# Second pass's token tiles loaded from ScalarE's queue, and a small recurrence's transposes and factors one place later

## The chip, the cores and the metric

The kernel runs on one core of a Trainium2 chip. The metric is the time of one execution on the device, in microseconds, as the median of the runs. A core has five engines with instruction streams of their own: TensorE (PE in the profile; its weight loads are PEld), VectorE (DVE), ScalarE (ACT), GpSimd (POOL) and SyncE (SP), which here only issues transfers. ACT, too, has a queue of transfers (ACTq); SP's is SPq. An engine works through its stream in order and waits at semaphores, so whatever stands behind a waiting instruction waits as well.

## What is computed

One inference step of a hybrid decoder with one layer, for a prompt of 2048 tokens and for 8 sample rows (one new token each). All of it starts from one projection of the normalised input:

```
h = xn @ w_in                      # 1024 columns in, 10,760 out
fq, fk, fv, ff, fz, hq, hf, hi, hz, mq, mz, ga, gb, gm = split(h)
A) forgetting attention, 8 heads x 64: fq, fk, fv, log_sigmoid(ff + b)
B) gated recurrence (HGRN2), 4 heads, state 128x128:
       f = lb + (1 - lb) * sigmoid(hf);  k = 1 - f
       S = f * S + k v;   o = silu(hq) S
M) cross-attention into 256 memory tokens, 4 heads x 128
branches: (A * silu(fz)) @ w_pa, (rmsnorm(B) * silu(hz)) @ w_pb, (M * silu(mz)) @ w_pm
y = rmsnorm(x + (sigmoid(ga) A' + sigmoid(gb) B' + sigmoid(gm) M') @ w_o)
```

For the 8 sample rows, A attends over 2048 cached positions of each row, in pages of 128 (keys, then values), M over 256 cached ones, and B makes one step of the recurrence from a state of 4 x 128 x 128 in DRAM for each row.

## The kernel before, in words

Products are made of float32 parts (a high part and the small rest, three matmuls for one), so TensorE is busy nearly all the time. The program runs in stages: normalisation with the first columns of the projection, then the dense stage (`project_and_decode`, about 133 to 899 us of the profiled execution), then the prompt's recurrence, attention and memory attention with the rest of the projection as filling, then the merge.

The change lies in the dense stage. It projects seven groups of 512 columns (`fq`, `mq`, `hf`, `hq`, `hz`, `fz`, `mz`, in this order) in two passes: the first over token tiles 0 to 7, the second over tiles 8 to 15. A token tile in SBUF (`x_first`, called `x_both` in this function) is 128 partitions x 8 KB, 1 MB with its two parts; there is room for eight. The stage is a row of 112 places, numbered t = 0 to 111 (`TICKS`); group n = t // 8, unit u = t % 8. At each place TensorE makes one unit: 24 matmuls of 128x512, with the sample rows' 16 matmuls ahead where a group of the first pass begins. The seventh group (`mz`) is the first pass's last, t = 48 to 55, and the second pass begins with the same group, t = 56 to 63. So while TensorE works on t = 48 to 55, tile u can be overwritten as soon as unit u has been made, and it is read again at t = 56 + u (`pe.wait_ge(x_loaded[u], 16)`, L2215).

What each engine does at a place is written out by hand, by place numbers, and the engines meet only in semaphores:

- ACT evicts the unit from PSUM to one of four stages (`evict`, L2254) and issues the store of the unit before (`store`, L2260). For groups of kind silu, DVE multiplies in between (L2285), and the store waits for that.
- SP issues the loads of weights (`load_raw`, L2152), of states, of cached pages (`dc_slot`, L1565) and of query rows (`dc_q`, L1573). Before the change it also loads the second pass's tiles (L2162 to L2166), ahead of all else of its place.
- POOL splits weights into two parts (L2181, L2183) and multiplies three of four cached page pairs with the query (`dc_slot` <- `dc_slot`,`dc_q`, L1664).
- DVE multiplies the fourth pair and reduces all of them (L1671), which frees the slot for SP's next load. There are four slots. Two pairs or fewer are due at a place.

`RecurSample` (START = 32; r = t - 32) makes the sample rows' recurrence in the same places. SP loads the sample's sigmoid and silu rows at r = 0 (L1324, L1325); PE turns them with eight small transposes (L1361) at r = 1; DVE makes from them the factors q_t, f_t and k_t (L1397 to L1401, nine instructions linked one by one) at r = 2; row b's state is updated by DVE at r = 3 + 2b (L1407, L1409, L1412) and read by PE at r = 4 + 2b (L1370).

`SampleRows` takes each group's sample rows through SBUF on ACT's queue; for `mz`, the last, ACT issues the two loads of `sr_part` (L1248) at t = 52, and DVE adds them (L1263) at t = 53. The softmax over the cached positions has its steps at t = 48 to 55: DVE adds the bias at t = 52 (L1755), ACT takes exp (L1773), DVE sums at t = 53 (L1759), and PE multiplies the sums with ones at t = 54 (L1818).

Of the kernel before, what the change touches and what calls it, by code (L numbers as in the profile page):

```python
# [1274 lines left out]
class RecurSample:  # L1275
# [78 lines left out]

    def tensor(self, pe, t):
        r = t - self.START
        if r == 1:
            pe.wait_ge(self.loaded, 32)
            for n, src in enumerate((self.sg, self.q)):
                for h in range(HH):  # L1360
                    m = pe.transpose(self.turned[:, n, h, :], src[:, h * P:(h + 1) * P], self.core.ident[0:B, 0:B])  # L1361
            m.then_inc(self.turned_ready, 1)
# [16 lines left out]
    def vector(self, dve, t):  # L1379
# [9 lines left out]
        if t == 4:  # L1389
# [2 lines left out]
            link(dve.reciprocal(total[:], total[:]))  # L1392
            link(dve.tensor_tensor(core.bound[:], shifted[:, 0, :], total[:], ALU.mult))
            link(dve.tensor_scalar(core.rest[:], core.bound[:], -1.0, 1.0, ALU.mult, ALU.add))
        if r == 2:
            dve.wait_ge(self.turned_ready, 1)
            link(dve.tensor_copy(self.q_t[:], self.turned[:, 1]))  # L1397
            for h in range(HH):
                link(dve.tensor_scalar(self.f_t[:, h, :], self.turned[:, 0, h, :], core.rest[:, h:h + 1],
                                       core.bound[:, h:h + 1], ALU.mult, ALU.add))  # L1400
                link(dve.tensor_scalar(self.k_t[:, h, :], self.f_t[:, h, :], -1.0, 1.0, ALU.mult, ALU.add))  # L1401
            dve.sem_inc(self.factors, 1)
# [619 lines left out]
def project_and_decode(nc, core, block, x_both, xs_both, w_ring, w_in, groups, sample, spilled, rows, lb_param, state_in,  # L2022
# [45 lines left out]
    with ExitStack() as ctx:  # L2068
# [79 lines left out]
        def _(sp):  # L2148
# [8 lines left out]
            for t in range(TICKS):  # L2157
                if t < U:
                    sp.dma_start(spilled[t], x_both[:, t].bitcast(F32)).then_inc(x_spilled, 16)
                if (G - 1) * U <= t < G * U:  # L2160
                    u = t - (G - 1) * U
                    if u == 0:  # L2162
                        sp.wait_ge(x_spilled, 16 * U)
                    sp.wait_ge(out_ready, event_at[G - 1, u] + 1)
                    sp.dma_start(x_both[:, u].bitcast(F32), spilled[U + u]
                                 ).then_inc(x_loaded[u], 16)  # L2166
                forget.sync(sp, t)
                recur.sync(sp, t)
                decode.sync(sp, t)
# [73 lines left out]
        def _(act):  # L2243
# [13 lines left out]
            def store(e):  # L2257
                act.wait_ge(taken, e + 1)
                rows_ = 2 * B if events[e][1] is None else P
                act.dma_start(place_of(e), stage[e % STAGES][0:rows_, :]).then_inc(stored[e % STAGES], 16)  # L2260

            for t in range(TICKS):
                for e in events_at(t):
                    evict(e)
                    if e >= 1:
                        store(e - 1)
                sums.sync(act, t)
                sums.scalar(act, t)
                recur.scalar(act, t)
# [1218 lines left out]
```

## Time and profile before

| | us |
|---|---|
| median of 3 runs | 2878.96 (2876.47 to 2882.74) |
| span of the profiled execution, first to last instruction | 2869.5 |
| the profiled span is shorter than the median by | 9.5 |
| PE busy in it | 2740.8 (96%) |
| DVE / ACT / POOL busy | 1592.5 / 1029.6 / 750.9 |
| mean granted TensorE clock | 0.988 |

The profile comes from one execution. Busy times are sums over an engine; idle times are given with what ended them (the releaser). A matmul's own duration of some 390 ns overlaps its neighbours': at the full clock one starts every 0.23 us. The granted clock is given as a share of full speed.

### The profile page before, as it was taken

The page shows a single profiled execution, that of the slowest core. Times are in us where ns is not written, and L with a number is a line of the kernel's source. Part 1 is how long each engine was busy: PE and PEld are TensorE (multiplying, and loading weights), DVE is VectorE, ACT ScalarE, POOL GpSimd, SP SyncE. Part 2 cuts the span into 40 slices and gives each one's busy share as a digit, 9 for nine tenths or more (in the row PEclk, how much of TensorE's full clock was granted, in tenths as well). Part 3 has the DMA queues.
Part 4 walks back from the last instruction along what each step waited for, and adds up shares of the span by engine and source line. Part 5 has one row for each costly group of instructions (what it writes and reads, how often), then busy time and mean ns, then how long its engine had stood idle before and what let it go on. Part 6 is the DMA issues. An engine that isn't in the chain of part 4 may idle for free.

```text
span 2869.5 us, 38273 instructions
## 1 busy us (share of the span) xinstructions
PE 2740.8 (96%) x13712; PEld 2243.5 (78%) x13712; DVE 1592.5 (55%) x3067; ACT 1029.6 (36%) x1952; POOL 750.9 (26%) x688
## 2 busy tenths in 40 slices
PE   7999989999999999898899999999999998999998
PEld 6778777777777878787678788878778877888886
DVE  7423577453443575776366666656654654554545
ACT  3211112333322444453355455545554332322322
POOL 5148775143245252533020050020020232000000
PEclk9999999999999999999999999999999999999999
DMA  5677779566546666656664475465345564333331
GB/s 184 253 262 229 231 245 322 188 184 197 178 153 234 202 220 205 221 190 213 218 186 131 147 225 169 141 182 153 124 143 187 201 226 160 103 128 104 119 120 55
DMA packets 287851, 525.96 MB, mean 183 GB/s; under 512 B 110334, under 2 KB 119103, under 8 KB 265391
## 3 DMA queue, kind: packets, MB, share of 16 engines
q1 hardware_dynamic: 228879, 313.55, 35.3%
q10 hardware_dynamic: 57024, 205.38, 20.6%
q0 software_dynamic: 1760, 4.59, 0.4%
q8 instruction: 109, 1.79, 0.3%
q14 instruction: 79, 0.65, 0.1%
HBM read 411.02 MB, written 112.41 MB: 182 GB/s over the span
## 4 chain that ended last, share of the span: by engine, by line
PE 70%; DMA 7%; POOL 6%; DVE 6%; issue 3%; SPq 2%; ACT 1%; ACTq 0%; DVEq 0%; POOLq 0%
PE fill_out L2651 21%; PE fox_o_sum L345 4%; PE fox_turned L391 4%; PE in_out L100 4%; PE in_out L101 4%; PE in_out L102 4%; DMA fill_x<-x_tiles 3%; PE mf_out L100 3%; PE mf_out L102 3%; PE mf_out L101 3%; POOL dc_slot L1664 2%; PE fox_scores L379 2%; PE mf_fin L100 2%; PE mf_fin L102 2%; PE mf_fin L101 2%
## 5 line engine op out<-in xcount | busy, mean ns | idle before, releaser
L2651 PE MATMUL fill_out<-keep_hi,fill_x 128*128 128x512 f32 x2112 | 731.4, 409 | 30.5 <-DMA fill_x<-x_tiles 18.6
L2651 PEld LDWEIGHTS fill_out<-keep_hi,fill_x 128*128 128x128 f32 x2112 | 387.4, 191 | 101.2 <-issue 23.7
L2651 PE MATMUL fill_out<-keep_lo,fill_x 128*128 128x512 f32 x1056 | 430.6, 408 | 0.0
L498 DVE TENSOR_TENSOR fox_pt_lo<-fox_turned,fox_pt_hi 128x512 fp32r<-128x512 f32 (+1 forms) x320 | 194.9, 609 | 159.5 <-ACT fox_pt_hi L443 157.1
L443 ACT ACTIVATE fox_pt_hi<-fox_turned 128x512 fp32r<-128x512 f32 (+1 forms) x320 | 170.5, 533 | 304.8 <-PE fox_turned L391 301.8
L2254 ACT ACTIVATE in_stage<-in_out 128x512 f32<-128x512 f32 (+1 forms) x119 | 71.0, 598 | 545.4 <-PE in_out L102 494.5
L484 DVE CUSTOM_DVE_ANT_0 fox_probs<-fox_scores,fox_bias 128x512 f32<-128x512 f32 (+2 forms) x320 | 187.1, 607 | 94.6 <-PE fox_scores L380 60.4
L2751 POOL CAST keep_hi<-fill_raw 128x512 fp32r<-128x512 f32 x72 | 48.9, 679 | 728.7 <-PE fill_out L2661 709.4
L2651 PEld LDWEIGHTS fill_out<-keep_lo,fill_x 128*128 128x128 f32 x1056 | 201.3, 191 | 31.3
L391 PE MATMUL fox_turned<-ident,fox_probs 128*128 128x128 f32 x1088 | 172.5, 274 | 8.4 <-ACT fox_probs L434 7.4
L434 ACT ACTIVATE fox_probs<-fox_probs,fox_neg_most 128x128 f32<-128x128 f32 (+15 forms) x128 | 153.3, 1198 | 14.1 <-ACT fill_stage L2677 9.8
L391 PEld LDWEIGHTS fox_turned<-ident,fox_probs 128*128 128x128 f32 x1088 | 129.1, 141 | 36.6 <-ACT fox_probs L434 10.5
L1664 POOL TENSOR_TENSOR dc_slot<-dc_slot,dc_q 128x1024 f32<-128x1024 f32 x54 | 136.1, 2524 | 62.3 <-DMA dc_slot<-in_cache_fox_k_dram 41.0
L2677 ACT ACTIVATE fill_stage<-fill_out 128x512 f32<-128x512 f32 (+1 forms) x140 | 83.4, 596 | 145.9 <-PE fill_out L2651 135.5
L379 PE MATMUL fox_scores<-fox_k_hi,fox_q_both 128*128 128x512 f32 (+2 forms) x320 | 123.0, 384 | 12.2 <-DVE fox_most L484 10.7
L345 PE MATMUL fox_o_sum<-fox_pt_lo,fox_v_both 128*128 128x512 f32 (+1 forms) x320 | 116.8, 365 | 0.0
L345 PE MATMUL fox_o_sum<-fox_pt_hi,fox_v_both 128*128 128x512 f32 (+1 forms) x320 | 115.4, 361 | 0.3 <-ACT fox_o_turned L452 0.2
L380 PE MATMUL fox_scores<-fox_k_lo,fox_q_both 128*128 128x512 f32 (+2 forms) x320 | 114.9, 365 | 0.0
L100 PE MATMUL in_out<-x_first,rest_hi 128*128 128x512 f32 x288 | 112.5, 391 | 1.9 <-POOL rest_lo L2183 1.9
L100 PE MATMUL in_out<-rest_hi,x_first 128*128 128x512 f32 x288 | 114.0, 396 | 0.0
L102 PE MATMUL in_out<-rest_lo,x_first 128*128 128x512 f32 x288 | 113.2, 393 | 0.0
L101 PE MATMUL in_out<-rest_hi,x_first 128*128 128x512 f32 x288 | 113.0, 393 | 0.0
(412 smaller groups left out, 6336.0 us busy)
## 6 DMA issues: line engine op xcount, KB each, us to landing
fill_x<-x_tiles ACTq DMA_DIRECT2D x130, 1024.0 KB, 5.4
dc_slot<-in_cache_fox_k_dram SPq DMA_DIRECT2D x128, 256.0 KB, 3.8
dc_slot<-in_cache_fox_v_dram SPq DMA_DIRECT2D x128, 256.0 KB, 3.4
in_raw<-in_w_in_dram SPq DMA_DIRECT2D x104, 256.0 KB, 4.1
plain<-fill_stage ACTq DMA_DIRECT2D x96, 256.0 KB, 5.1
turned<-in_stage ACTq DMA_DIRECT2D x64, 256.0 KB, 3.9
fill_raw<-in_w_in_dram SPq DMA_DIRECT2D x56, 256.0 KB, 2.9
mf_g_in<-gated SPq DMA_DIRECT2D x51, 256.0 KB, 3.0
```

The costliest lines, as they stand in the source:

```text
L100: pe.matmul(out, a[0], b[0], start=first, stop=False)
L101: pe.matmul(out, a[1], b[0], start=False, stop=False)
L102: return pe.matmul(out, a[0], b[1], start=False, stop=last)
L345: last = pe.matmul(o_sum[:, skip:BANK], v_both[h % 2][:, j, :], p[:, zeta % PT_SLOTS, skip:BANK], start=(j == 0 and m == 0), stop=(j == 4 ...
L379: pe.matmul(out, q_both[:, i * P:(i + 1) * P], k_hi[:, keys], start=True, stop=False)
L391: last = pe.transpose(bank_of(st)[:, t * P:(t + 1) * P], probs_of(4 * q + t, j * P, (j + 1) * P), core.ident[:])
L434: act.activation(probs_of(i, 0, (i + 1) * P), probs_of(i, 0, (i + 1) * P), ACT.Exp, bias=neg_most[:, slot:slot + 1], accum_out=row_sum[:, ...
L443: act.activation(pt_hi[:, zeta % PT_SLOTS, skip:BANK], bank_of(st)[:, skip:BANK], ACT.Copy).then_inc(hi_ready, 1)
L484: dve.tensor_tensor_reduce(probs_of(i, c * BANK, c * BANK + width), scores[s % S_BANKS][:, 0:width], bias[:, c * BANK:c * BANK + width], 1 ...
L498: dve.tensor_tensor(pt_lo[:, b, skip:BANK], bank_of(st)[:, skip:BANK], pt_hi[:, b, skip:BANK].bitcast(F32), ALU.subtract).then_inc(turned_ ...
L1664: eng.tensor_tensor(slot, slot, self.q[r % self.QS][:].to_broadcast([P, self.GP, W]), ALU.mult).then_inc(signal, 1)
L2651: ins = pe.matmul(self.out[n % self.OUTS][:], x, w, start=(k == 0 and term == 0), stop=(ends and term == 2))
```

## The change

Two edits. The loads of the second pass's eight tiles leave SP's stream, where each was the first thing of its place, and stand in ACT's stream, behind the eviction of the place's unit and the store of the one before, and ahead of ACT's transfers and activations for the sample rows. The conditions on which they wait are the same. And in `RecurSample` the transposes go from r = 1 to r = 2 (t = 33 to t = 34) and the factors from r = 2 to r = 3 (t = 34 to t = 35), where they stand ahead of row 0's state update; all else of the recurrence stays.

```diff
@@ class RecurSample
     def tensor(self, pe, t):
         r = t - self.START
-        if r == 1:
+        if r == 2:
             pe.wait_ge(self.loaded, 32)
...
-        if r == 2:
+        if r == 3:
             dve.wait_ge(self.turned_ready, 1)
             link(dve.tensor_copy(self.q_t[:], self.turned[:, 1]))
@@ project_and_decode, SP
                 if t < U:
                     sp.dma_start(spilled[t], x_both[:, t].bitcast(F32)).then_inc(x_spilled, 16)
-                if (G - 1) * U <= t < G * U:
-                    u = t - (G - 1) * U
-                    if u == 0:
-                        sp.wait_ge(x_spilled, 16 * U)
-                    sp.wait_ge(out_ready, event_at[G - 1, u] + 1)
-                    sp.dma_start(x_both[:, u].bitcast(F32), spilled[U + u]
-                                 ).then_inc(x_loaded[u], 16)
                 forget.sync(sp, t)
@@ project_and_decode, ACT
+            def load_rest(u):
+                if u == 0:
+                    act.wait_ge(x_spilled, 16 * U)
+                act.wait_ge(out_ready, event_at[G - 1, u] + 1)
+                act.dma_start(x_both[:, u].bitcast(F32), spilled[U + u]).then_inc(x_loaded[u], 16)
+
             for t in range(TICKS):
                 for e in events_at(t):
                     evict(e)
                     if e >= 1:
                         store(e - 1)
+                if t // U == G - 1:
+                    load_rest(t % U)
                 sums.sync(act, t)
```

On VectorE, places t = 34 and 35, before. The two reductions belong to t = 34, and so does the multiplication into `in_stage` behind them; the factors are L1397 to L1401, the state update L1407 to L1412.

```order
175 L1397 COPY rs_q_t<-in_small 128x32
176 L1399 TENSOR_SCALAR rs_f_t<-in_small,limits 128x8
177 L1401 TENSOR_SCALAR rs_k_t<-rs_f_t 128x8
...
183 L1401 TENSOR_SCALAR rs_k_t<-rs_f_t 128x8
184 L1671 TENSOR_REDUCE dc_scores<-dc_slot 128x16 x2
185 L2285 TENSOR_TENSOR in_stage<-in_stage,in_out 128x512
186 L1407 TENSOR_TENSOR rs_v<-rs_v,rs_k_t 128x512
187 L1409 TENSOR_TENSOR rs_state<-rs_state,rs_f_t 128x512
188 L1412 TENSOR_TENSOR rs_state<-rs_state,rs_v 128x512
```

The same places on VectorE after (L2285 is L2286 now):

```order
175 L1671 TENSOR_REDUCE dc_scores<-dc_slot 128x16 x2
176 L2286 TENSOR_TENSOR in_stage<-in_stage,in_out 128x512
177 L1397 COPY rs_q_t<-in_small 128x32
178 L1399 TENSOR_SCALAR rs_f_t<-in_small,limits 128x8
179 L1401 TENSOR_SCALAR rs_k_t<-rs_f_t 128x8
...
185 L1401 TENSOR_SCALAR rs_k_t<-rs_f_t 128x8
186 L1407 TENSOR_TENSOR rs_v<-rs_v,rs_k_t 128x512
187 L1409 TENSOR_TENSOR rs_state<-rs_state,rs_f_t 128x512
188 L1412 TENSOR_TENSOR rs_state<-rs_state,rs_v 128x512
```

The nine instructions of the factors have gone behind the two reductions; what stands ahead of the state update's end is the same set.

On ScalarE, place t = 52 and the beginning of t = 53, before: an eviction, the store of the unit before, the two loads of `sr_part`, the exp.

```order
231 L2254 ACTIVATE in_stage<-in_out 128x512 [waits in_stored3,in_out_ready]
232 L2260 DMA plain<-in_stage 128x512 [waits in_taken]
233 L1248 DMA sr_part<-sample 8x512 [waits in_stored2,sr_stored]
234 L1248 DMA sr_part<-sample 8x512
235 L1773 ACT_TABLE_LOAD
236 L1773 ACTIVATE dc_scores<-dc_scores 128x1024 [waits dc_exp_asked]
237 L2254 ACT_TABLE_LOAD [waits in_stored0]
```

The same on ScalarE after:

```order
235 L2247 ACTIVATE in_stage<-in_out 128x512 [waits in_stored3,in_out_ready]
236 L2253 DMA plain<-in_stage 128x512 [waits in_taken]
237 L2259 DMA x_first<-x_tiles 128x2048 [waits in_out_ready]
238 L1248 DMA sr_part<-sample 8x512 [waits in_stored2,sr_stored]
239 L1248 DMA sr_part<-sample 8x512
240 L1773 ACT_TABLE_LOAD
241 L1773 ACTIVATE dc_scores<-dc_scores 128x1024 [waits dc_exp_asked]
```

A load of 1 MB now stands directly ahead of the two small loads on the same queue.

On SyncE, places t = 48 and 49, before; the change takes the rows of L2165 out and leaves the rest in its order.

```order
654 L2165 DMA x_first<-x_tiles 128x2048 [waits in_out_ready,in_x_spilled]
655 L1341 DMA out_dram<-rs_state 128x4x128 [waits rs_ready]
656 L1573 DMA dc_q<-rows_s 128x512 [waits dc_reduced] x2
657 L1565 DMA dc_slot<-in_cache_mem_k_dram 128x512 [waits dc_reduced]
658 L1565 DMA dc_slot<-in_cache_mem_k_dram 128x512
...
661 L2165 DMA x_first<-x_tiles 128x2048 [waits in_out_ready]
662 L1573 DMA dc_q<-rows_s 128x512 [waits dc_reduced] x2
```

So SP no longer waits at these places for TensorE's unit, only for free slots and finished states.

## Rows read from the trace of the kernel before

**Rows 1.** The page: busy time by engine.

```profile
PE 2740.8 (96%) x13712; PEld 2243.5 (78%) x13712; DVE 1592.5 (55%) x3067; ACT 1029.6 (36%) x1952; POOL 750.9 (26%) x688
```

**Rows 2.** Waits of PE, 340 to 510 us: total us, times, longest us.

```profile
PE in_small L1370 <- DVE rs_state L1412: 8.9, 2, 8.1
PE in_small L1361 <- DMA in_small_row<-rows_s: 3.4, 1, 3.4
PE in_small L1818 <- DVE dc_sums L1759: 2.4, 1, 2.4
PE in_extra L1370 <- DVE rs_state L1412: 1.3, 2, 1.1
PE in_wide L1836 <- DVE keep_lo L1681: 0.7, 1, 0.7
```

**Rows 3.** Windows: us, busy (instructions) of PE, PEld, DVE, ACT, POOL; granted clock; DMA.

```profile
351.50:356.00 4.50, 4.50 (x15) 3.53 (x14) 1.28 (x2) 0.00 (x0) 3.19 (x2) 0.62 0.81 250
432.00:438.00 6.00, 6.00 (x17) 4.75 (x17) 1.15 (x2) 0.00 (x0) 5.92 (x4) 0.54 0.95 271
504.00:509.00 5.00, 4.85 (x12) 3.12 (x13) 4.90 (x11) 1.45 (x3) 0.00 (x0) 0.50 0.70 245
```

**Rows 4.** Timeline of DVE, 354 to 372 us: start, us, line, op [idle before, releaser].

```profile
357.58 0.18 DVE L1397 COPY rs_q_t<-in_small 128x32 f32<-128x32 f32 x1
358.65 1.94 DVE L1401 TENSOR_SCALAR rs_k_t<-rs_f_t 128x8 f32<-128x8 f32 x1
360.95 2.00 DVE L1401 TENSOR_SCALAR rs_k_t<-rs_f_t 128x8 f32<-128x8 f32 x1
363.65 2.35 DVE L1671 TENSOR_REDUCE dc_scores<-dc_slot 128x16 f32<-128x1024 f32 x2
368.81 1.66 DVE L1412 TENSOR_TENSOR rs_state<-rs_state,rs_v 128x512 f32<-128x512 f32 x1
```

**Rows 5.** Timeline of POOL, 357 to 370 us.

```profile
358.17 4.75 POOL L1664 TENSOR_TENSOR dc_slot<-dc_slot,dc_q 128x1024 f32<-128x1024 f32 x2
364.80 2.41 POOL L1664 TENSOR_TENSOR dc_slot<-dc_slot,dc_q 128x1024 f32<-128x1024 f32 x1
```

**Rows 6.** Timeline of PE: the first wait, the longest, and the last before the second pass.

```profile
350.97 0.66 PE L1361 MATMUL in_small<-ident,in_small_row 8*128 8x8 f32 x8 [3.38 <-DMA in_small_row<-rows_s]
430.35 1.87 PE L1370 MATMUL in_small<-rs_q_t,rs_state 128*128 128x8 f32 x8 [8.14 <-DVE rs_state L1412]
501.98 0.55 PE L1818 MATMUL in_small<-dc_ones,dc_sums 128*8 128x1 f32 x16 [2.38 <-DVE dc_sums L1759]
```

**Rows 7.** Waits of SP's queue, 455 to 520 us.

```profile
SPq L2165 <- PE in_out L102: 10.3, 3, 4.7
SPq L1573 <- DVE dc_scores L1671: 8.5, 3, 6.6
```

**Rows 8.** Line L2165, the eight tile loads: starts, and time to landing.

```profile
L2165 SPq DMA_DIRECT2D x_first<-x_tiles x8: 327/382/643, 462.8 to 514.0; - x8
...
DMA to landing us min/median/max: 5.6/8.5/10.1
```

**Rows 9.** Timeline of POOL at 490 us: a product whose query row came late.

```profile
489.94 2.40 POOL L1664 TENSOR_TENSOR dc_slot<-dc_slot,dc_q 128x1024 f32<-128x1024 f32 x1 [3.46 <-DMA dc_q<-rows_s]
```

**Rows 10.** Line L1573 at 476.0 us, then at 480.9 us: time to landing.

```profile
DMA to landing us min/median/max: 3.3/3.3/3.3
...
DMA to landing us min/median/max: 8.9/8.9/8.9
```

**Rows 11.** Timeline of ACT at 488 us and of DVE, 495 to 502 us.

```profile
488.78 0.64 ACTq L1248 DMA_DIRECT2D sr_part<-sample  x2
495.23 1.51 DVE L1263 TENSOR_TENSOR sr_part<-sr_part 8x512 f32<-8x512 f32 x1
497.38 1.75 DVE L1418 TENSOR_TENSOR in_small_row<-in_small_row 8x512 f32<-8x512 f32 x1
499.95 1.97 DVE L1759 TENSOR_REDUCE dc_sums<-dc_scores 128x64 f32<-128x1024 f32 x1
```

## The prediction

> **What bounds the kernel now.** I read the page first: TensorE is busy for 2740.8 us of a span of 2869.5 [rows 1], so an edit that removes no matmul can gain only where TensorE waits, or where it runs at the lower clock. The second view is the waits of PE between 340 and 510 us, the stretch of the places that the change touches [rows 2]. The reader is to see there that TensorE waits for SP's, DVE's and POOL's small work for the sample rows: 3.4 us for the rows to be turned (L1361), 8.9 and 1.3 us for updated states (L1370), 2.4 us for the sums of the softmax (L1818), 0.7 us for a split value (L1836). No tile load (`x_first`) stands among them. The third view is the windows [rows 3]: behind three of the waits the granted clock is not 1 but 0.62, 0.54 and 0.50, that is, for most of these windows the lower of the two levels, 1.2 GHz. A window of 4.50 us at 0.62 loses 1.7 us, 6.00 us at 0.54 lose 2.8, 5.00 us at 0.50 lose 2.5. With its spell, the wait at t = 33 costs 3.4 + 1.7 = 5.1 us, the long one at t = 44 costs 8.1 + 2.8 = 10.9, and the pair at t = 54 costs 2.4 + 0.7 + 2.5 = 5.6. These three are what the change can win; the rest of the program is not touched by it and shifts as a whole.
>
> **The turning and the factors, one place later.** The wait of 3.38 us at L1361 ends at 350.97, when SP's two loads have landed [rows 6]. TensorE's unit between t = 33 and t = 34 takes 24 starts of 0.23 us, 5.5 us, which is more than 3.38, so the transposes at t = 34 find their rows there, and this wait and its slow spell go: 5.1 us. What is late next? At t = 36 TensorE needs row 0's state, which DVE now finishes at 368.81 + 1.66 = 370.5 [rows 4]. TensorE would come there 5.1 us earlier, and DVE does not follow it: none of DVE's work between 357 and 370 us waits for TensorE. So all 5.1 us turn into a longer wait at t = 36, and what counts is when DVE has the state after the change.
>
> That I work out in DVE's new order. Now the factors run from 357.58 to 363.50, 5.9 us for nine instructions; two of them (L1401) last 1.94 and 2.00 us and end when POOL's products end, at about 360.6 and 362.9 (two products in 4.75 us from 358.17) [rows 4, 5]. After the change DVE stands at 357.58 before two reductions whose products end at those same times. It idles, and is through with the second at 362.9 + 1.2 = 364.1 (2.35 us for two), with the multiplication into `in_stage` at 364.7. Then come the factors: 5.9 us again if they meet two products, 5.9 - 3.6 = 2.3 us if none (both long ones as short as the others). POOL has one product there, 364.80 to 367.21 [rows 5], and splits of weights behind it; I take a value in between, 4.2 us. Then the state update, now from 366.50 (the reductions from 363.65 with 2.35 us, the multiplication with 0.5 to 0.6 behind them) to 370.47, 4.0 us, or 2.0 us if POOL leaves it alone, as the excess of L1412 over the 0.7 us of such an instruction suggests. Ends: 364.7 + 2.3 + 2.0 = 369.0 and 364.7 + 5.9 + 4.0 = 374.6; my value 364.7 + 4.2 + 4.0 = 372.9. Against 370.5 that is -1.5 to +4.1 us, taken as **+2.4**. What the change moves are DVE's idle 4 us: now they are filled with the factors, then they are not.
>
> Does this delay reach the end? SP's next loads wait for DVE's reductions, and POOL's and DVE's next products for these loads, so the loop of four slots passes it on. TensorE itself has room (it waits 8.1 us at t = 44), so only DVE's time counts, and the wait at t = 44, which ends with row 4's state [rows 6], ends later by the same amount. The two reductions of t = 34, on the other side, end 1.9 to 3.1 us earlier than now and free their slots earlier; all of t = 35's behind them come later. I count no gain for that, and keep -3.1 us as the bound for a loop that gets ahead.
>
> A rule bears on the long L1401. The row shows 1.94 us for 8 columns, ended with POOL's product [rows 4, 5]. The Trainium skill, page "SBUF — State Buffer", section "Who interferes with whom", says that a DVE `tensor_scalar` in a two-port mode and a GpSimd instruction take a shared pair of ports in turn, the later one blocked until the first ends; by that rule at most the one product and the splits of that stretch can block the moved factors, and the sum would be nearer its lower end. The trace agrees on the blocking.
>
> **The tile loads on ACT's queue.** SP gives away eight issues of 0.33 to 0.64 us [rows 8] and waits of 10.3 us in three places for TensorE's unit [rows 7]. ACT takes them: 8 x 0.33 to 0.64 us, while it is busy for a third of the time [rows 1]; its wait is one that the eviction ahead has already seen fulfilled. The tiles themselves are not late: today the last is issued at 514.0 and lands 5.6 to 10.1 us later [rows 8], while its unit, t = 63, starts some 40 us after. That costs nothing and keeps doing so.
>
> The gain is on SP's queue. A query row issued right behind a tile and a state took 8.9 us to land, one with no fresh tile ahead 3.3 us [rows 10], and POOL idled 3.46 us for the first, before the last product of the cached keys at 489.94 [rows 9]. With tiles away and SP's waits gone, these products come some 5 us earlier; DVE's sums of t = 53 no longer wait for them. But the same place holds another load: the two of `sr_part`, issued on ACT's queue at 488.78, whose sum L1263 stands ahead of the softmax's sum on DVE (495.23) [rows 11]. After the change a tile of 1 MB is issued directly ahead of them. It lands 5.6 to 10.1 us after 488.8, at 494.4 to 498.9, median 497.3, and I take it that the small ones land with it. From L1263's start to L1759's end it takes now 499.95 + 1.97 - 495.23 = 6.7 us, of which some 2.6 us are L1263, L1418 and L1759 being longer than the 0.7, 0.7 and 1.2 us of their kind; POOL would have finished its splits by then, so 4.1 us. L1759 would end at 497.3 + 4.1 = 501.4, now 501.9: **-0.5 us**. TensorE comes there at 501.98 - 2.38 = 499.6 [rows 6]. Bounds: 494.4 + 4.1 = 498.5 is before TensorE arrives, and the whole 5.6 us are won; 498.9 + 6.7 = 505.6 is a loss of 3.7.
>
> **Sum.** +2.4 - 0.5 = +1.9 us on the profiled 2869.5; the median lies 9.5 us above that span, and I apply the same difference: 2878.96 + 1.9 = 2880.9 us.
>
> **Rivals.** (1) Faster: ACT's queue delivers `sr_part` early, since its tile no longer shares a ring with SP's loads, and the loop of slots gets ahead by the early reductions: -3.1 - 5.6 = -8.7, 2870.3 us. For it: TensorE's spells are long and hang on single waits; against: `sr_part` behind 1 MB. It needs both parts, or the wait at t = 44 shortened. (2) Slower: the tile ahead of `sr_part`. If this lands at 498.9 and the chain stays at 6.7 us, and the factors meet POOL twice, +4.1 + 3.7 = +7.8, 2886.8 us. It decides from L1263 starting behind 495.2: from there on each microsecond of landing is one of TensorE's. For it: tiles issued in the busy stretch took a median of 8.5 us; against: the ring ahead of it is emptier. (3) The move does nothing for SP's loads: they share the same engines with the tiles, land when they did, and the sums stay at 501.9: +2.4 alone, 2881.4 us. The Trainium skill, page "DMA: Bandwidth & Descriptors", section "Issuing engines are not separate DMA queues", says that transfers from different engines run on the same 16 DMA engines and interleave, so that another issuer saves only issue time; by the rule the sum is this rival's. The pair of 8.9 and 3.3 us [rows 10] speaks against it.
>
> **Chances.** My forecast 0.48, rival 1 0.22, rival 2 0.20, rival 3 0.10. A measurement of this kernel can tell some 0.2%, 5.8 us, from no change. Forecast and rival 3 lie within it, so faster 0.22, same 0.58, slower 0.20. Range: from rival 1's time to just over rival 2's, 2870.5 to 2887.
>
> **What would show it.** In the profile after: L1361 without idle time ahead; L1370's first instance behind a wait of 5 us or more, at about 373; its long wait at t = 44 ending near 433 rather than 430.35, with low clock behind both; `dc_q` landing in 3 to 5 us at all of t = 48 to 52; DVE idle before L1263, ended by the load of `sr_part`; L1818 still waiting. The prediction is wrong if TensorE's wait at t = 44 has shrunk by more than its later arrival explains, if L1263 waits for nothing, or if a wait for a tile (L2208 there) appears.

## The result, and the profile after

| | us |
|---|---|
| before, median of 13 runs | 2878.19 (2872.75 to 2882.74) |
| after, median of 13 runs | 2887.42 (2881.98 to 2892.71) |
| ratio after / before | 1.0038, 95% interval 1.0030 to 1.0045 |
| span of the profiled execution after | 2885.2 (its own time 2887.15) |
| mean granted TensorE clock in it | 0.984 |

The change makes the kernel 0.38% slower: 9.2 us by the medians, 8.6 to 13.0 by the interval. That is just above the range of the prediction (2887.0), and beyond the 0.2% that a measurement tells from no change.

No engine has more work; the page's busy times after answer to [rows 1]:

```profile
PE 2743.9 (95%) x13712; PEld 2246.7 (78%) x13712; DVE 1598.2 (55%) x3067; ACT 1029.0 (36%) x1952; POOL 749.6 (26%) x688
```

The spans of the two profiled executions differ by 15.7 us, the medians by 9.2: the profiled execution of before was a quick one, its span 8.7 us under the median of 2878.19, where that of after lies 2.2 us under its own. So below I compare not positions but distances inside a trace. The waits of PE after, 340 to 560 us (total us, times, longest us), answer to [rows 2]:

```profile
PE in_small L1370 <- DVE rs_state L1412: 21.6, 2, 15.0
PE in_small L1818 <- DVE dc_sums L1759: 6.6, 1, 6.6
PE in_extra L1370 <- DVE rs_state L1412: 1.1, 1, 1.1
PE in_small L1813 <- DVE dc_spread L1751: 0.7, 1, 0.7
PE in_wide L1836 <- DVE keep_lo L1681: 0.7, 1, 0.7
```

The wait at L1361 is gone. In its place the wait for states has grown from 8.9 to 21.6 us, and the one for the softmax's sums from 2.4 to 6.6. The same two in the timeline of PE after (start, us, line, operation, idle before and what ended it), for [rows 6]:

```profile
380.44 0.81 PE L1370 MATMUL in_small<-rs_q_t,rs_state 128*128 128x8 f32 x3 [15.04 <-DVE rs_state L1412]
440.63 0.59 PE L1370 MATMUL in_small<-rs_q_t,rs_state 128*128 128x8 f32 x2 [6.56 <-DVE rs_state L1412]
516.46 0.55 PE L1818 MATMUL in_small<-dc_ones,dc_sums 128*8 128x1 f32 x16 [6.63 <-DVE dc_sums L1759]
```

All three are followed by a spell at the lower clock. Windows of after, columns as in [rows 3], with one from the transposes, where the clock is now full:

```profile
353.00:357.00 4.00, 4.00 (x23) 3.07 (x23) 1.03 (x2) 0.60 (x1) 3.92 (x4) 1.00 0.46 136
380.00:386.00 6.00, 5.56 (x18) 4.80 (x19) 6.00 (x7) 0.00 (x0) 0.00 (x0) 0.54 0.33 99
440.00:446.00 6.00, 5.37 (x17) 4.60 (x18) 3.43 (x4) 0.00 (x0) 5.56 (x5) 0.50 0.87 258
516.00:522.00 6.00, 4.86 (x28) 2.82 (x29) 5.86 (x13) 3.89 (x5) 0.00 (x0) 0.50 0.61 208
```

**VectorE at t = 35, after**, for [rows 4]:

```profile
364.19 1.22 DVE L1671 TENSOR_REDUCE dc_scores<-dc_slot 128x16 f32<-128x1024 f32 x1 [3.48 <-POOL dc_slot L1664]
366.52 1.22 DVE L1671 TENSOR_REDUCE dc_scores<-dc_slot 128x16 f32<-128x1024 f32 x1 [1.11 <-POOL dc_slot L1664]
...
368.25 0.18 DVE L1397 COPY rs_q_t<-in_small 128x32 f32<-128x32 f32 x1
...
368.79 1.92 DVE L1401 TENSOR_SCALAR rs_k_t<-rs_f_t 128x8 f32<-128x8 f32 x1
...
371.62 0.98 DVE L1401 TENSOR_SCALAR rs_k_t<-rs_f_t 128x8 f32<-128x8 f32 x1
...
372.96 1.94 DVE L1401 TENSOR_SCALAR rs_k_t<-rs_f_t 128x8 f32<-128x8 f32 x1
375.05 0.93 DVE L1407 TENSOR_TENSOR rs_v<-rs_v,rs_k_t 128x512 f32<-128x512 f32 x1
375.90 1.74 DVE L1409 TENSOR_TENSOR rs_state<-rs_state,rs_f_t 128x512 f32<-128x512 f32 x1
377.68 2.71 DVE L1412 TENSOR_TENSOR rs_state<-rs_state,rs_v 128x512 f32<-128x512 f32 x1
```

And POOL beside it, for [rows 5]:

```profile
368.34 2.34 POOL L1664 TENSOR_TENSOR dc_slot<-dc_slot,dc_q 128x1024 f32<-128x1024 f32 x1
...
371.32 1.26 POOL L2176 TENSOR_TENSOR keep_lo<-in_raw,keep_hi 128x512 fp32r<-128x512 f32 x1
372.54 2.34 POOL L1664 TENSOR_TENSOR dc_slot<-dc_slot,dc_q 128x1024 f32<-128x1024 f32 x1
...
375.51 1.58 POOL L2176 TENSOR_TENSOR keep_lo<-in_raw,keep_hi 128x512 fp32r<-128x512 f32 x1
377.06 2.78 POOL L1664 TENSOR_TENSOR dc_slot<-dc_slot,dc_q 128x1024 f32<-128x1024 f32 x1
```

Read the ends against each other. The three long L1401 end at 370.71, 372.60 and 374.90; POOL's product ends at 370.68, its split at 372.58, its next product at 374.88. L1409 and L1412 end at 377.64 and 380.39, 0.55 us behind the split (377.09) and the product (379.84). So five of DVE's instructions each waited for one of POOL's, three products and two splits, as their ends say; I had counted one product.

**Place t = 52 and 53, after**, for [rows 9] and [rows 11]: the timelines of ACT, of POOL and of DVE.

```profile
501.36 0.45 ACTq L2259 DMA_DIRECT2D x_first<-x_tiles  x1
501.90 0.68 ACTq L1248 DMA_DIRECT2D sr_part<-sample  x2
```

```profile
502.77 2.40 POOL L1664 TENSOR_TENSOR dc_slot<-dc_slot,dc_q 128x1024 f32<-128x1024 f32 x1 [3.65 <-DMA dc_q<-rows_s]
```

```profile
511.61 0.68 DVE L1263 TENSOR_TENSOR sr_part<-sr_part 8x512 f32<-8x512 f32 x1 [3.46 <-DMA sr_part<-sample]
...
514.42 1.98 DVE L1759 TENSOR_REDUCE dc_sums<-dc_scores 128x64 f32<-128x1024 f32 x1
```

The last product still waits 3.65 us for its query row, and the sum of `sr_part` 3.46 us for its load. The row's time to landing (line L1573, issued at 491.10), where the row of before has 8.9 [rows 10]:

```profile
DMA to landing us min/median/max: 11.5/11.5/11.5
```

And the eight tiles (L2259), for [rows 8]:

```profile
L2259 ACTq DMA_DIRECT2D x_first<-x_tiles x8: 444/445/671, 473.1 to 528.1; - x8
...
DMA to landing us min/median/max: 5.2/8.2/9.5
```

### The profile page after: what moved, and what is told of

Its sections match the earlier page's. It is cut to its first block, busy times and chain, and to the rows that moved or that the text cites. A ratio compares the mean times of both kernels' runs of the same rounds, so it can differ in the third digit from the quotient of the medians.

```text
span 2885.2 us, 38273 instructions
## 1 busy us (share of the span) xinstructions
PE 2743.9 (95%) x13712; PEld 2246.7 (78%) x13712; DVE 1598.2 (55%) x3067; ACT 1029.0 (36%) x1952; POOL 749.6 (26%) x688
## 4 chain that ended last, share of the span: by engine, by line
PE 70%; DMA 7%; DVE 6%; POOL 5%; SPq 3%; issue 3%; ACT 1%; ACTq 0%; DVEq 0%; POOLq 0%
PE fill_out L2652 22%; PE fox_o_sum L345 4%; PE fox_turned L391 4%; PE in_out L100 4%; PE in_out L102 4%; PE in_out L101 4%; PE mf_out L100 3%; PE mf_out L101 3%; PE mf_out L102 3%; PE fox_scores L379 2%; DMA fill_x<-x_tiles 2%; PE mf_fin L100 2%; PE mf_fin L102 2%; PE mf_fin L101 2%; PE fox_scores L380 2%
## 5 line engine op out<-in xcount | busy, mean ns | idle before, releaser
L1671 DVE TENSOR_REDUCE dc_scores<-dc_slot 128x16 f32<-128x1024 f32 (+1 forms) x72 | 85.2, 1209 | 55.6 <-POOL dc_slot L1664 55.6
```

## The experiments

Twelve kernels beside the two. Each ratio is against the kernel before on the same chip, where that one's median was 2878.16 us for e1 to e4, 2878.70 for e5 to e8, 2880.91 for e9 to e11 and 2879.27 for e12; so medians of different rows are not to be compared to the microsecond, and the ratios as recorded differ from the quotients of the medians by up to 0.11%. "Distances" are four stretches read from each profiled execution: **state**, from DVE's multiplication of t = 33 (L2285 or L2286) to the end of row 0's state (after: 380.39 - 360.03 = 20.36); **to t = 44**, from there to the end of PE's wait at t = 44 (440.63 - 380.39 = 60.24); **to sums**, from L1370 at t = 46 to L1818 (516.46 - 456.77 = 59.69); **stage**, from the same multiplication to the end of the last dense matmul (912.38 - 360.03 = 552.35). They come from one execution each. In before, e2, e3, e5 and e11, whose tile loads are alike, **to sums** runs from 54.6 to 57.4, so a difference of 2 us there shows nothing by itself.

| kernel | median | ratio (95%) | state | to t = 44 | to sums | stage |
|---|---|---|---|---|---|---|
| before | 2878.19 | | 13.48 | 59.88 | 55.06 | 541.9 |
| after | 2887.42 | 1.0038 (1.0030, 1.0045) | 20.36 | 60.24 | 59.69 | 552.4 |
| e1 tiles only | 2882.07 | 1.0006 (0.9994, 1.0018) | 13.69 | 60.12 | 56.95 | 543.2 |
| e2 recurrence only | 2885.91 | 1.0019 (1.0009, 1.0029) | 19.93 | 60.40 | 55.12 | 553.9 |
| e3 transposes only | 2879.01 | 0.9999 (0.9986, 1.0012) | 13.42 | 61.26 | 57.40 | 544.7 |
| e4 after, small loads first | 2887.87 | 1.0031 (1.0019, 1.0044) | 19.86 | 60.48 | 58.90 | 552.2 |
| e5 before, k from PSUM | 2875.96 | 0.9996 (0.9984, 1.0009) | 12.37 | 61.19 | 54.58 | 541.9 |
| e6 after, k from PSUM | 2881.37 | 1.0006 (0.9993, 1.0019) | 16.82 | 58.54 | 57.54 | 545.8 |
| e7 late tiles | 2869.66 | 0.9980 (0.9965, 0.9996) | 13.49 | 59.85 | 52.24 | 535.7 |
| e8 e7 and e5 | 2869.37 | 0.9972 (0.9958, 0.9986) | 12.48 | 61.08 | 52.26 | 536.0 |
| e9 late tiles, ACT's queue | 2867.94 | 0.9953 (0.9937, 0.9969) | 13.59 | 59.64 | 52.26 | 536.7 |
| e10 tiles behind the rows | 2874.78 | 0.9984 (0.9968, 1.0000) | 13.49 | 60.80 | 52.85 | 541.8 |
| e11 dose | 2883.48 | 1.0018 (1.0002, 1.0034) | 22.27 | 60.47 | 56.12 | 555.9 |
| e12 e9 and e5 | 2871.80 | 0.9975 (0.9962, 0.9988) | 11.71 | 60.86 | 53.85 | 536.6 |

**e1_tiles_only and e2_recur_only: the two parts alone.** e1 is the change without the edits in `RecurSample`, e2 is only these:

```diff
@@ def tensor
-        if r == 1:
+        if r == 2:
@@ def vector
-        if r == 2:
+        if r == 3:
```

> Only the tile loads stand on ScalarE's queue; the recurrence is as before. Theory S (two separate costs: the moved factors, some 7 to 10 us, and the tile ahead of the two loads of sr_part, some 4 us): 3 to 5 us slower than the kernel before, L1263 idle for 3 to 4 us before it, the wait at L1818 at 6 to 7 us, and the long wait of L1370 (t = 44) as before, ending near 430. Rival R (the tile loads are the main cost): 8 us slower or more. Rival N (only the recurrence costs anything): within 1.5 us of the kernel before.

> Only the recurrence's transposes and factors stand one place later; the tile loads are SyncE's. Theory S: 5 to 8 us slower; no wait at L1361, a first wait of 10 to 15 us at L1370 (t = 36), the one at t = 44 ending 5 to 10 us later than before, and L1818's wait as before, 2 to 3 us. Rival R: within 2 us of the kernel before.

e1: 2882.07 us, 1.0006, which can't be told from no change; that is under the 3 to 5 us that I expected, and L1263 did not wait in it. e2: 2885.91 us, 1.0019 (2.6 to 8.3 us), as expected. So the recurrence part alone is clearly slower and the tiles alone are not. The two ratios add up to 1.0025, the change has 1.0038; whether the rest is something that the two parts cost only together, or the uncertainty of the ratios, is not shown. In e1's trace the way to the sums is 1.9 us longer, which is within the spread named above; what is clear is that the last product waits 5.98 us for a query row that lands 11.7 us after its issue; in e2's, where the tiles are on SP's queue, it lands 8.9 us after it, as before.

**e3_transposes_only: TensorE's part of the move alone.**

```diff
@@ def tensor
-        if r == 1:
+        if r == 2:
```

> The kernel before with PE's eight transposes alone one place later (t = 34); VectorE's factors stay at their place ahead of the two reductions. TensorE's wait at L1361 goes. Theory V (the loop of VectorE, GpSimd and SyncE sets the time between 350 and 450 us, TensorE's own wait there counts nothing): within 1.5 us of the kernel before, with the first L1370 waiting about 5 us more than now and the one at t = 44 ending at the same time. Rival T (TensorE's wait at L1361 counts for itself): 3 to 5 us faster.

2879.01 us, 0.9999. The wait at L1361 is down to 0.58 us and the one at t = 36 up to 7.43, and the state is ready as before:

```profile
355.10 0.26 PE L1361 MATMUL in_small<-ident,in_small_row 8*128 8x8 f32 x2 [0.58 <-DMA in_small_row<-rows_s]
...
374.29 0.38 PE L1370 MATMUL in_small<-rs_q_t,rs_state 128*128 128x8 f32 x1 [7.43 <-DVE rs_state L1412]
```

So the wait at t = 33, with the slow spell behind it, was worth nothing that can be told: TensorE waits as much or more at t = 36, where it waited 0.74 us before. The loss of e2 is in where DVE's factors stand, and it does not come from TensorE's side.

**e4_small_first: after, the loads of `sr_part` ahead of the tile.**

```diff
+                sums.sync(act, t)
                 if t // U == G - 1:
                     load_rest(t % U)
-                sums.sync(act, t)
```

> The changed kernel with ScalarE's two loads of sr_part ahead of the tile at t = 52 instead of behind it; nothing else. Theory Q (they land late because they stand behind 1 MB on the same queue): 3 to 6 us faster than the changed kernel (so 4 to 7 us slower than the kernel before), no idle time ended by sr_part before L1263, the wait at L1818 back to 0 to 3 us. Rival B (they land late since all queues are busy there): no faster than the changed kernel by more than 1 us, L1263 still idle for some 3 us.

2887.87 us, 1.0031 (1.0019 to 1.0044, the change 1.0030 to 1.0045): nothing is given back that can be told, where I expected 3 to 6 us. L1263 no longer waits for its load, but L1818 still waits 5.05 us. DVE's reduction of the last product stands ahead of everything of t = 53, and that is late by its query row (landing 11.6 us):

```profile
500.15 2.41 POOL L1664 TENSOR_TENSOR dc_slot<-dc_slot,dc_q 128x1024 f32<-128x1024 f32 x1 [5.94 <-DMA dc_q<-rows_s]
...
502.60 1.22 DVE L1671 TENSOR_REDUCE dc_scores<-dc_slot 128x8 f32<-128x1024 f32 x1 [6.54 <-POOL dc_slot L1664]
...
505.46 1.52 DVE L1263 TENSOR_TENSOR sr_part<-sr_part 8x512 f32<-8x512 f32 x1
```

L1263 starts 52.2 us behind L1370 of t = 46 (505.46 - 453.29), where after the change DVE would have been free for it at 51.4 and waited until 54.8; and from L1263's start to L1759's end it now takes 6.7 us instead of 4.8. So of the 3.46 us of waiting most is lost again, in part to the late row. The order of the two on ACT's queue, on which my rival 2 hung, is not by itself what costs.

**e5_k_psum_before and e6_k_psum_after: the factors without POOL's ports.** Same values, but k_t is made from the turned rows in PSUM instead of from f_t in SBUF, as f_t is (k = rest - rest x turned; `core.less` is bound - 1, that is -rest, made by one more small instruction at t = 4).

```diff
-  link(dve.tensor_scalar(self.k_t[:, h, :], self.f_t[:, h, :], -1.0, 1.0, ALU.mult, ALU.add))
+  link(dve.tensor_scalar(self.k_t[:, h, :], self.turned[:, 0, h, :], core.less[:, h:h + 1],
+                         core.rest[:, h:h + 1], ALU.mult, ALU.add))
```

> The kernel before, with k_t computed from the turned rows in PSUM (k = rest - rest * turned) instead of from f_t in SBUF; same values, one small VectorE instruction more at t = 4. Theory P (the long instances of L1401 wait for GpSimd's products, and VectorE's time there counts one to one): no instance of that line over 0.5 us, factors in 2.3 to 2.6 us instead of 5.9, and 2 to 4 us faster than the kernel before. Rival L (the time is lost elsewhere in the loop of slots all the same): factors shorter, the kernel within 1 us of before. Rival D (the length comes from the link between the instructions, not from SBUF operands): the factors stay at 5 to 6 us.

> The changed kernel with the same edit to k_t. Theory P: factors in 2.3 to 2.6 us instead of 6.7, the first L1370's wait some 4 us shorter than the 15.0 of the changed kernel, and 3 to 5 us faster than the changed kernel (4 to 7 us slower than the kernel before). Rival D: as the changed kernel.

All four k_t now take 0.28 to 0.29 us in both, beside the same products; the nine factors take 2.75 us instead of 5.92 (before) and 6.65 (after). In the timeline of DVE of e5 the gain then goes into idle time ahead of the reductions, and the multiplication of the state (L1409 before, L1411 here) meets a product:

```profile
361.19 0.28 DVE L1400 TENSOR_SCALAR rs_f_t<-in_small,limits 128x8 f32<-128x8 f32 x1
361.51 0.28 DVE L1402 TENSOR_SCALAR rs_k_t<-in_small,limits 128x8 f32<-128x8 f32 x1
362.15 1.22 DVE L1673 TENSOR_REDUCE dc_scores<-dc_slot 128x16 f32<-128x1024 f32 x1 [0.36 <-POOL dc_slot L1666]
364.52 1.22 DVE L1673 TENSOR_REDUCE dc_scores<-dc_slot 128x16 f32<-128x1024 f32 x1 [1.15 <-POOL dc_slot L1666]
...
366.90 2.90 DVE L1411 TENSOR_TENSOR rs_state<-rs_state,rs_f_t 128x512 f32<-128x512 f32 x1
```

So e5 gains 1.1 us of state and no time that can be told (2875.96, 0.9996), where I expected 2 to 4 us: an earlier state is not passed on, since the way from it to the end of the wait at t = 44 grows from 59.9 to 61.2 us. In e6, where nothing stands between the factors and the state, the state is ready 3.5 us earlier than after (16.82 against 20.36) and the stage is 6.6 us shorter (545.8 against 552.4); 2881.37 us, 1.0006, against 1.0038 for the change. So the blocked k_t are half of the state's delay (3.5 of 6.9 us) and, by these ratios, most of the time that the recurrence part cost; what is left, with the tiles' part in it, can't be told from no change.

**e7_late_tiles: the 1 MB away from the query rows.** Before, with the tiles loaded five places later, t = 53 to 60, behind the last query row.

```diff
-                if (G - 1) * U <= t < G * U:
-                    u = t - (G - 1) * U
+                if (G - 1) * U + 5 <= t < G * U + 5:
+                    u = t - (G - 1) * U - 5
```

> The kernel before with the eight tile loads on SyncE's queue as there, but five places later each (t = 53 to 60), behind the stretch in which the cached keys' last products wait for their query rows; each still has three units' time before it is read. Theory M (what the tiles cost is their 1 MB beside the query rows, on whichever queue): the last dc_q lands in 3 to 5 us instead of 8.9 (11.5 with the tiles on ScalarE's queue), L1818 waits 0 to 1 us, no wait for a tile appears, 3 to 6 us faster than the kernel before. Rival W (the query rows are slow for themselves, each being 128 copies of one row): dc_q as before, within 1 us of the kernel before. A tile that comes too late would show as a wait at t = 56 to 63 and a slower kernel.

2869.66 us, 0.9980. That is the gain expected; the row's landing is not, I had 3 to 5 us. No wait of PE is left between t = 46 and the second pass, not even for a tile; the last query row lands in 6.5 us, and the product waits 0.26 us for it where it waited 3.46 [rows 9]. The window that answers to [rows 3]'s last is at the full clock:

```profile
503.00:508.00 5.00, 5.00 (x38) 3.68 (x38) 4.90 (x10) 2.60 (x4) 0.00 (x0) 1.00 0.64 186
```

The stage is 6.2 us shorter (535.7 against 541.9), near the 5.6 at which the prediction priced the waits at t = 54 with their slow spell.

The transfers fit this. Windows of 456 to 500 us: before, after, e7, e9. They lie at the same times, not at the same places: after's places come some 10 us later, and from 465.9 to 509.9 us, its stretch for the same places, it moves 348 GB/s at a share of 0.94.

```profile
456.00:500.00 44.00, 43.26 (x204) 34.87 (x202) 32.18 (x35) 9.84 (x14) 21.12 (x13) 1.00 0.98 357
```

```profile
456.00:500.00 44.00, 42.53 (x204) 34.12 (x205) 34.37 (x35) 4.99 (x11) 17.17 (x7) 1.00 0.91 321
```

```profile
456.00:500.00 44.00, 44.00 (x208) 35.23 (x207) 37.45 (x39) 10.30 (x16) 22.96 (x13) 1.00 0.84 288
```

```profile
456.00:500.00 44.00, 44.00 (x208) 35.59 (x207) 37.49 (x41) 11.50 (x20) 22.69 (x13) 1.00 0.80 272
```

Before the change the 16 DMA engines are busy for 98% of this stretch and move 357 GB/s: they are full. The Trainium skill, page "SBUF — State Buffer", section "Summary: rules for kernel authors", says to reckon with about 358 GB/s between HBM and SBUF. The mean of this stretch agrees, but its last 18 us move more, so that here 358 is no limit, and the measurement decides:

```profile
482.00:500.00 18.00, 17.44 (x78) 14.00 (x78) 11.17 (x14) 7.25 (x9) 10.80 (x8) 1.00 1.04 410
```

**e8_late_tiles_k_psum: e7 and e5 together.** Its diff is those two.

> Both of the last two edits on the kernel before: tiles five places later on SyncE's queue, and k_t from PSUM. If the two costs are separate and VectorE's loop sets the time: the sum of both gains, 5 to 9 us faster than the kernel before. If one hides the other: no faster than the better of the two.

2869.37 us, 0.9972: not to be told from e7. The state is 1.0 us earlier, the way from it to t = 44 1.2 us longer (59.9, 61.1), as in e5; the two gains do not add up.

**e9_late_tiles_act and e10_tiles_behind_rows_sp: is it the queue, the order, or the bytes?** e9 is e1 with the tiles at t = 53 to 60; e10 is before with SP's tile loads behind the query rows and pages of their place.

```diff
@@ e9, against e1
-                if t // U == G - 1:
-                    load_rest(t % U)
+                if (G - 1) * U + 5 <= t < G * U + 5:
+                    load_rest(t - (G - 1) * U - 5)
@@ e10, against before
-                if (G - 1) * U <= t < G * U:
-                    u = t - (G - 1) * U
-                    ...
                 forget.sync(sp, t)
                 recur.sync(sp, t)
                 decode.sync(sp, t)
+                if (G - 1) * U <= t < G * U:
+                    u = t - (G - 1) * U
+                    ...
```

> The recurrence as before; the eight tile loads on ACT's queue, but at t = 53 to 60, behind the query rows' places, as the late tiles on SP's queue were (2869.7 us, ratio 0.998). Theory (what a tile costs is its 1 MB in flight beside the query rows and sr_part, not the queue that issues it): like the late tiles on SP's queue, 2867 to 2872 us, the last query row landing in about 6.5 us, no wait at L1818. Rival (ACT's queue is itself the worse place, because its stores and small loads come behind the tiles): 2874 us or more, and a wait of ACT or of a store that was not there with SP's queue.

> The kernel before with the tile loads at their places t = 48 to 55 on SP's queue, but issued behind the query rows and cached pages of the place instead of ahead of them. Theory A (order on one queue matters: what is issued ahead of a row delays it, what is issued behind doesn't): the last query row lands in 4 to 7 us instead of 8.9, the wait at L1818 falls below 1 us, 2873 to 2876 us. Theory B (all transfers in flight share the engines, whatever their order): a tile of the place before is still in flight, the row lands in 8 to 9 us as before, L1818 waits 2 us or more, 2877 to 2880 us.

e9: 2867.94 us, 0.9953 (6 runs), the row landing in 6.3 us, no wait at L1818. On ACT's queue late tiles are as good as on SP's; at these places the queue costs nothing that can be told. e10: 2874.78 us, 0.9984, with an interval that reaches 1.0, so no change that is clear, and it does not decide between the two theories. The row lands in 8.8 us, as before; a tile, that of the place before, is still issued 1.3 us ahead of it (478.73 and 480.04), just as one is before the change (479.56 and 480.88). So what stands ahead of this row is the same in both. But the row is issued 2.0 us earlier (31.9 us behind t = 46's L1370, against 34.0), and the wait at L1818 falls to 0.5 us. Of the waits of PE of e10 (there is one of 1.1 us at L1836 behind it):

```profile
PE in_small L1818 <- DVE dc_sums L1759: 0.5, 1, 0.5
```

**e11_dose: DVE's time put in by hand.** Before, with 29 copies ahead of row 0's update.

```diff
+                if b == 0:
+                    for _ in range(29):
+                        link(dve.tensor_copy(self.q_t[:], self.turned[:, 1]))
                 dve.wait_ge(self.state_loaded[i], 32 * (b // 2 + 1))
```

> The kernel before with 29 copies of 128x32 out of PSUM on DVE ahead of row 0's state update at t = 35, each linked to the one before, about 0.22 us each, 6.4 us in all: the same delay of DVE that the change's recurrence part brings (6.5 us), with TensorE's transposes and the factors where they were. Theory (DVE's time ahead of the state updates counts one for one as far as the loop of four slots passes it on, nothing else of the recurrence part matters): row 0's state ends at about 377, the wait at t = 44 ends 5 to 6.5 us later than 430.35, and the time is 2883 to 2885 us. Rival (the delay of DVE is taken up by idle time before t = 44, and the recurrence part costs through TensorE's slow spells or the early reductions): the wait at t = 44 ends within 2 us of 430.35, and the time is 2877 to 2880 us.

2883.48 us, 1.0018 (0.6 to 9.8 us): slower, and within the 2883 to 2885 that the theory gave; but the kernel before stood at 2880.91 on this chip, 2.7 us above the median from which I had reckoned, so that the hit is partly luck. The copies take 6.49 us, and behind them L1412 and L1415 (L1409 and L1412 of before) meet a split and a product as they do after the change:

```profile
370.15 6.49 DVE L1408 COPY rs_q_t<-in_small 128x32 f32<-128x32 f32 x29
376.67 0.88 DVE L1410 TENSOR_TENSOR rs_v<-rs_v,rs_k_t 128x512 f32<-128x512 f32 x1
377.47 1.75 DVE L1412 TENSOR_TENSOR rs_state<-rs_state,rs_f_t 128x512 f32<-128x512 f32 x1
379.25 2.71 DVE L1415 TENSOR_TENSOR rs_state<-rs_state,rs_v 128x512 f32<-128x512 f32 x1
```

The state is ready 8.8 us later, and the wait at t = 44 ends 9.4 us later; I had expected 5 to 6.5. The runs scatter (2880.67 to 2898.39), and this trace is of one at 2892.2, so the size per microsecond of dose stays rough. The sign is shown, and that DVE's time alone, with TensorE's transposes and the reductions where they were, delays the wait at t = 44.

**e12_late_act_k_psum: e9 and e5 together.**

> Late tiles on ACT's queue (2867.9 us, ratio 0.9953) together with k_t made from the PSUM values, the recurrence at its old places. Theory (each microsecond by which DVE has row 0's state earlier is one of the time): k_t from PSUM takes some 1.0 to 1.7 us off the state's time as in the kernel before (12.4 us after the multiplication of t = 33 instead of 13.5), so 2866 to 2867 us, ratio 0.994 to 0.997. Rival (nothing is left to gain there, since other waits have taken its place): the same as without it, 2868 to 2870 us. The two differ by less than a measurement tells apart; the run is made mainly for the fastest version, and the trace shows the state's time.

2871.80 us, 0.9975. The state is earlier (11.71), the time is not: the gain expected over e9 did not show. e7, e8, e9 and e12 all beat both kernels and can't be told apart with certainty; their ratios lie from 0.9953 to 0.9980.

## Why the prediction was wrong

It gave 2880.9 us, no measurable change, range to 2887; it is 2887.42, slower. Step by step:

- **The wait at L1361 goes, and all of it comes back at t = 36**: right. The wait there is 15.04 us long, and e3 gives the move of the transposes no price that can be told (0.9999).
- **What counts is when DVE has row 0's state, +2.4 us, bounds -1.5 to +4.1**: the mechanism right, the size wrong, and above the upper bound. The working gave 372.9 - 356.99 = 15.9 us from the multiplication of t = 33; it measured 20.36. The terms: start of the factors 7.7 us, measured 8.2; the factors 4.2, measured 6.65 (368.25 to 374.90); the state's update with its short gap ahead 4.0, measured 5.5. The misses add up to 4.4 us. The step that failed is "POOL has one product there, and splits of weights behind it; I take a value in between", and with it the upper bound, which reckoned the factors at their old 5.9 and the update at its old 4.0. After the change POOL has three products between 368 and 380 us, and its splits block as well (372.58, 377.09). The second product could have been read from the trace of before, where it starts inside the stretch that I gave to the factors and the update (364.7 to 372.9), just behind the rows that I took:

```profile
370.63 3.26 POOL L1664 TENSOR_TENSOR dc_slot<-dc_slot,dc_q 128x1024 f32<-128x1024 f32 x1 [0.71 <-DMA dc_slot<-in_cache_fox_k_dram]
```

This product comes 13.6 us behind the multiplication of t = 33, after a wait for its slot; after the change it comes at 12.5 us (372.54 - 360.03), with no wait. That agrees with slots that come free earlier by the two early reductions, for which I had counted nothing; no run has these reductions earlier without the factors behind them. I also leaned on the Trainium skill, page "SBUF — State Buffer", section "Who interferes with whom", to move the value down, by counting the instructions that could block; the rule of blocking holds here, and the same section has it for a DVE instruction with two SBUF inputs, as L1409 and L1412 are. The count was mine.
- **The delay passes to the wait at t = 44 one for one**: right for a delay. From the state's end to that wait's end it is 59.9 us before, 60.2 after, 58.5 to 61.3 in all fourteen traces, for states ready 11.7 to 22.3 us behind the multiplication. For an earlier state it does not hold: at 11.7 to 12.5 us (e5, e8, e12) this way is 60.9 to 61.2, and the wait ends within 0.8 us of where it did.
- **The query rows would land in 3 to 5 us with the tiles on ACT's queue, products 5 us earlier**: wrong, and wrong in sign. The last is issued no earlier (34.3 us behind L1370 of t = 46, before 34.0) and lands in 11.5 us instead of 8.9, in e1, e4 and e6 in 11.6 to 11.7. I took one pair of rows, 8.9 and 3.3 us [rows 10], for the effect of a tile ahead on the same queue. Most of it is something else: with no tile near, the same two rows take 6.3 to 6.6 and 3.0 to 3.4 us (e7, e8, e9, e12). SP issues four cached pages of 256 KB and a state's store right ahead of the last one, which is the likely reason; no run takes them away. The tile's share on SP's queue is the 2.4 us or so that are left, and on ACT's queue it is twice that, not nothing. The rule of my rival 3 (the Trainium skill, page "DMA: Bandwidth & Descriptors", section "Issuing engines are not separate DMA queues") fits e7 and e9, where the queue makes no difference. With early tiles it does not: the row lands 2.6 us later when they come from ACT, and there the measurement decides.
- **`sr_part` lands with its tile, -0.5 us, bounds -5.6 to +3.7**: the load came 9.7 us after its issue (501.90 to 511.61, the end of DVE's wait), inside the 5.6 to 10.1 taken, and the chain behind it took 4.8 us where I took 4.1. But L1818 waits 4.25 us more than before and the way to the sums is 4.6 us longer: the term's sign was wrong, its bound passed. It also was not the only late load: the row was late too, and e4 shows that an early `sr_part` alone gives nothing back that can be told.
- **The sum.** In the traces +6.9 for the state and +4.6 for the sums; by the ratio 8.6 to 13.0 us in all. Rival 2, slower at 2886.8, comes nearest, with the right first half (factors meet POOL) and a second half that e4 does not bear out.

Open: why the rows land 2.6 us later with early tiles on ACT's queue than on SP's. A tile on ACT's queue may get its share beside SP's whole queue instead of standing in it; no run separates this. The share of time for which the DMA engines are busy does not explain it: in the kernels with early tiles it is alike for both queues (0.91 to 0.98 from 456 to 500 us). Open too is why e1's 1.9 us on the way to the sums becomes 4.6 together with the recurrence part; part of it is the wait for `sr_part`, which e1 does not have.

## What to carry to other kernels

A wait that is moved away from the engine that bounds is worth only what the next thing it waits for gives back: follow the slower chain (here DVE and POOL) and price the move in that chain's time. When small instructions are moved on an engine that shares ports with another, count the other engine's instructions for the place as it will be, over the whole stretch of the moved work and not only as the old trace shows it, or read the operand from PSUM; and expect no time from it where the engine then only idles (e5). A large load that nobody needs for long belongs where the transfers have room, on whichever queue: moving eight loads of 1 MB by five places brought 0.2 to 0.5%, while moving them to another queue at the same places brought nothing (1.0006) and made a row that others wait for land 2.6 us later.

## What the runs showed of the hardware

- A `tensor_scalar` of 128x8 from SBUF took 0.17 to 0.20 us alone and up to 2.0 us beside POOL; the three long ones after the change ended within 0.03 us of POOL's instruction. The same from PSUM took 0.28 or 0.29 us in every instance of e5 and e6. A split of weights blocked it as a product did (the ends at 372.60 and 372.58).
- A `tensor_tensor` of 128x512 with both inputs in SBUF, 0.7 us alone, took up to 2.90 us (e5); after the change two of them ended 0.55 us behind POOL's instruction.
- A query row of 128x512 that is issued right behind four pages took 6.3 to 6.6 us to land without tiles (DMA engines busy for 78 to 84% of 456 to 500 us), 8.8 to 9.0 with tiles on its own queue (91 to 98%), 11.5 to 11.7 with tiles on ACT's (91 to 97%); the rows issued 5 us earlier, with nothing just ahead of them, 3.0 to 3.4.
- Between 482 and 500 us the kernel before moved 410 GB/s, a DMA share of 1.04 by the profile's count.
- The three waits of PE after the change, of 15.0, 6.6 and 6.6 us, were each followed by a window at a granted clock of 0.50 to 0.54, so mostly the 1.2 GHz level, where the window ahead of them, at the transposes that no longer wait, stands at 1.00, the 2.4 GHz level.
